# Layer 1's windowed attention: units of one head group against units of two, masked and reduced in one instruction, weights divided after the product with V

## The chip, the cores and the metric

One core of a Trainium2 chip runs the whole program in one launch. TensorE (PE) multiplies into PSUM, eight banks of 512 fp32 columns; VectorE (DVE) and ScalarE (ACT) read PSUM and SBUF; GpSimd (POOL) and SyncE (SP) prepare and fetch weights. The metric is device microseconds of an execution.

## The reference, cut to what matters

The program is a two-layer block (512 tokens, 256 context tokens, width 1024) followed by a second block. The change touches the attention of layer 1: 16 query heads of 64 in 4 key-value groups, blocks of 128 queries, each seeing the key blocks within a distance of 128 and all context keys, and a sink per head that enters the softmax's sum only.

```
q = apply_rope(q, cos, sin) * scale; k = apply_rope(k, cos, sin)
mask = (|q_pos - k_pos| <= 128) & (0 <= k_pos < length)
def attend_block(q_blk, k_blk, v_blk, m):
    s_loc = where(m, einsum('bqhgd,bshd->bhgqs', q_blk, k_blk), NEG_INF)
    s_ctx = einsum('bqhgd,bchd->bhgqc', q_blk, kc)
    p = sink_softmax(concatenate([s_loc, s_ctx]), sink)
    return (einsum('bhgqs,bshd->bqhgd', p[..., :384], v_blk)
            + einsum('bhgqc,bchd->bqhgd', p[..., 384:], vc))
y = out @ w_o
```

## The kernel before

Each engine has its own program, written in order by hand; semaphores tie them together, and no scheduler moves anything. Wide products run as three fp32r products (high and low halves of weights and activations, lines 539 to 541). Products inside the attention are plain fp32; each is two passes in the trace.

The queries lie as `qT`, the keys as `kT`, two heads to a tile, one on partitions 0 to 63, the other on 64 to 127. A unit is one block of 128 queries and one key-value group (four heads), 16 units in all. Units of the first and last block have 2 x 128 local and 256 context columns (512); those of the two middle blocks 3 x 128 + 256 (640). The loop at line 749 runs 18 iterations; iteration n scores unit n and finishes unit n - 2:

- PE: context scores of four heads (line 764), local scores (line 769), transposes of unit n - 2's weights (`turn`, line 656), up to three steps of the modulation work left over from layer 0's feed-forward (lines 615 to 624), and per key block the product of V with the transposed weights into partitions 0 to 63 of bank 7 (`apply`, line 668).
- DVE: adds the mask to the local scores (line 1997), takes the maximum of two heads at a time (line 1802), the sink and the negation (1806 to 1810), one over the sum (1820, 1822), multiplies the weights by it (1829), copies every other transposed block out of PSUM (1846), and subtracts the rounded result (1852).
- ACT: copies the context scores out of PSUM (1307), exponentials with a running sum (1152; its sum shows as a small extra instruction), the other transposed blocks (1168), and the rounded result (1174).

The masks arrive by DMA from ACT's queue (line 1274), before the projections of layer 1; PE waits for them there (line 728). After the attention comes the product with `w_o`.

## Time and profile before

| | us |
|---|---|
| median of 3 runs (lowest, highest) | 3213.95 (3212.33, 3214.91) |
| the profiled execution | 3215.39 |
| its span, first to last instruction | 3213.9 |
| TensorE busy in it | 2908.6 (90%) |
| VectorE, ScalarE, GpSimd busy | 1276.9, 1124.4, 1043.9 |
| mean granted TensorE clock | 0.918 of full speed |

The span is 1.5 us shorter than its execution. The granted clock has two levels, 1.2 and 2.4 GHz; 0.50 in a stretch is the first, 1.00 the second. A row with "x8" merges eight instructions; its duration runs from the first start to the last end, and ends of TensorE's instructions are modelled. "<-" names what released an engine that had sat idle.

### The profile page before, as it was taken

How to read it: one execution, taken by the hardware profiler on the slowest of the kernel's cores; microseconds unless marked ns; L12 is line 12 of the kernel's file. 1: busy time of each engine (PE TensorE's matmuls, PEld its weight loads, DVE VectorE, ACT ScalarE, POOL GpSimd, SP SyncE). 2: the span in 40 equal slices, each digit the busy share in tenths (PEclk: the TensorE clock that was granted, in tenths of full speed). 3: DMA queues.
4: the chain of work that ended last, by engine and by line, in shares of the span. 5: the costliest groups of instructions: out<-in, count | busy, mean ns of one | idle time of the engine just before them, and what ended most of it. 6: DMA issues, size and time to landing. Idle time of an engine off the chain costs nothing.

```text
span 3213.9 us, 33099 instructions
## 1 busy us (share of the span) xinstructions
PE 2908.6 (90%) x13284; PEld 2302.5 (72%) x13284; DVE 1276.9 (40%) x2067; ACT 1124.4 (35%) x1726; POOL 1043.9 (32%) x447
## 2 busy tenths in 40 slices
PE   5977899999999888989999989997789899889997
PEld 4866778888888764437888867786655478778885
DVE  5785343223222445654322333423544521251324
ACT  4212433223223324443333334641234432343422
POOL 3433534334333223003444432230111034334442
PEclk7988899999999988889999989986778999989998
DMA  5322322222222212002333231122011023323231
GB/s 194 99 92 66 111 66 92 86 73 92 79 81 77 70 49 76 20 0 79 99 99 99 85 101 63 55 75 67 27 37 33 14 76 99 115 68 103 92 99 65
DMA packets 72282, 246.74 MB, mean 77 GB/s; under 512 B 8129, under 2 KB 8769, under 8 KB 72129
## 3 DMA queue, kind: packets, MB, share of 16 engines
q1 hardware_dynamic: 64944, 228.78, 22.2%
q10 hardware_dynamic: 7184, 15.84, 1.4%
q8 instruction: 106, 1.74, 0.2%
q14 instruction: 48, 0.39, 0.0%
HBM read 240.40 MB, written 4.19 MB: 76 GB/s over the span
## 4 chain that ended last, share of the span: by engine, by line
PE 78%; DVE 11%; ACT 6%; issue 2%; DMA 2%; POOL 1%; ACTq 0%; DVEq 0%; SPq 0%
PE psum L539 19%; PE psum L540 19%; PE psum L541 19%; PE psum L668 3%; DVE conv L1885 2%; DVE scratch L1750 2%; PE psum L656 2%; ACT scores L1152 1%; DVE small L1802 1%; PE psum L615 1%; PE psum L569 1%; PE psum L571 1%; PE psum L570 1%; PE psum L616 1%; POOL w_lo L2358 1%
## 5 line engine op out<-in xcount | busy, mean ns | idle before, releaser
L2358 POOL TENSOR_TENSOR w_lo<-w_raw,w_hi 128x1024 fp32r<-128x1024 f32 (+2 forms) x443 | 1043.7, 2363 | 2137.2 <-ACT w_hi L1050 2136.7
L539 PE MATMUL psum<-h_hi,w_hi 128*128 128x512 f32 (+1 forms) x2128 | 792.8, 373 | 22.9 <-DVE psum L1898 19.5
L540 PE MATMUL psum<-h_lo,w_hi 128*128 128x512 f32 (+1 forms) x2128 | 784.5, 369 | 0.0
L541 PE MATMUL psum<-h_hi,w_lo 128*128 128x512 f32 (+1 forms) x2128 | 784.3, 369 | 0.0
L1050 ACT CAST w_hi<-w_raw 128x1024 fp32r<-128x1024 f32 (+2 forms) x451 | 456.5, 1016 | 384.9 <-PE psum L541 251.1
L1750 DVE SCALAR_TENSOR_TENSOR scratch<-psum,params,scratch 128x511 f32<-128x511 f32 (+3 forms) x400 | 268.2, 689 | 575.3 <-ACT scratch L1117 531.1
L539 PEld LDWEIGHTS psum<-h_hi,w_hi 128*128 128x128 f32 x2128 | 406.8, 191 | 97.3 <-DVE psum L1898 21.2
L540 PEld LDWEIGHTS psum<-h_lo,w_hi 128*128 128x128 f32 x2128 | 406.5, 191 | 69.3 <-issue 1.9
L541 PEld LDWEIGHTS psum<-h_hi,w_lo 128*128 128x128 f32 x2128 | 405.6, 191 | 66.7
L539 PE MATMUL psum<-g_hi,w_hi 128*128 128x512 f32 (+1 forms) x704 | 257.1, 365 | 3.1 <-DVE g_lo L1774 3.1
L540 PE MATMUL psum<-g_lo,w_hi 128*128 128x512 f32 (+1 forms) x704 | 256.9, 365 | 0.0
L541 PE MATMUL psum<-g_hi,w_lo 128*128 128x512 f32 (+1 forms) x704 | 256.5, 364 | 0.0
L1117 ACT ACTIVATE scratch<-psum,params 128x512 f32<-128x512 f32 (+1 forms) x132 | 104.5, 791 | 421.0 <-PE psum L541 402.3
L1787 DVE SCALAR_TENSOR_TENSOR xall<-psum,mod,xall 128x512 f32<-128x512 f32 x96 | 60.6, 659 | 321.4 <-PE psum L541 309.3
L539 PEld LDWEIGHTS psum<-g_hi,w_hi 128*128 128x128 f32 x704 | 134.2, 191 | 25.5 <-ACT g_hi L1130 3.9
L540 PEld LDWEIGHTS psum<-g_lo,w_hi 128*128 128x128 f32 x704 | 133.9, 190 | 21.1
L541 PEld LDWEIGHTS psum<-g_hi,w_lo 128*128 128x128 f32 x704 | 133.6, 190 | 21.1
L615 PE MATMUL psum<-w_hi,cond_w 128*128 128x512 f32 x192 | 96.2, 501 | 47.5 <-POOL w_lo L2358 23.1
L1885 DVE SCALAR_TENSOR_TENSOR conv<-psum,params,conv 128x798 f32<-128x798 f32 x120 | 125.7, 1048 | 3.8
L616 PE MATMUL psum<-w_lo,cond_w 128*128 128x512 f32 x192 | 91.7, 477 | 0.0
L615 PEld LDWEIGHTS psum<-w_hi,cond_w 128*128 128x128 f32 x192 | 44.6, 232 | 65.5 <-issue 54.4
L668 PE MATMUL psum<-scratch,v_tok 128*64 128x512 f32 x144 | 83.2, 678 | 5.7 <-ACT scratch L1168 3.4
(344 smaller groups left out, 3650.8 us busy)
## 6 DMA issues: line engine op xcount, KB each, us to landing
w_raw<-in_up SPq DMA_DIRECT2D x132, 512.0 KB, 3.5
w_raw<-in_mod SPq DMA_DIRECT2D x96, 512.0 KB, 3.5
w_raw<-in_down SPq DMA_DIRECT2D x48, 512.0 KB, 3.5
w_raw<-in_gate SPq DMA_DIRECT2D x24, 512.0 KB, 3.5
w_raw<-in_in_ab SPq DMA_DIRECT2D x20, 512.0 KB, 3.5
w_raw<-in_down_end SPq DMA_DIRECT2D x24, 384.0 KB, 3.1
w_raw<-in_xbc SPq DMA_DIRECT2D x16, 512.0 KB, 3.4
w_raw<-in_qk SPq DMA_DIRECT2D x10, 512.0 KB, 3.5
```

What stands on the lines that cost most here:

```text
L539: T.matmul(to, hi[:, k, :], a_hi, start=k == 0, stop=False)
L540: T.matmul(to, hi[:, k, :], a_lo, start=False, stop=False)
L541: ins = T.matmul(to, lo[:, k, :], a_hi, start=False, stop=k == kt - 1)
L615: T.matmul(dst, cw[:, 2 * g + k, :], hi[:, k, :], start=g == 0 and k == 0, stop=False)
L616: ins = T.matmul(dst, cw[:, 2 * g + k, :], lo[:, k, :], start=False, stop=g == 3 and k == 1)
L656: ins = T.transpose(dst[0:n, h * P:(h + 1) * P], u.s[:, h, c0:c0 + n], ident)
L668: T.matmul(o, v, pt[0:n, :], start=u.first and j == 0, stop=u.last and j == len(u.keys) - 1).then_inc(*applied.tick((u.tag, u.n, j)))
L1050: S.copy(w_hi[i % NHALF][:, 0:size], raw[i % NRAW][:, 0:size]).then_inc(*weight_hi.tick(i))
L1117: S.activation(scratch[slot][:, 0:width], ps(key, 2)[:, 0:width], ACT.Identity, scale=param(conv_w, (base * 3 + centre) * 44 + tile), **bi ...
L1750: V.scalar_tensor_tensor(dst[:, to], src[:, of], tap, dst[:, to], ALU.mult, ALU.add).then_inc(*tapped.tick(key if last else (key, shift, who),
L1885: V.scalar_tensor_tensor(conv[:, t, :], u_padded[:, j:j + CW], param("conv_b", j * 4 + t), conv[:, t, :], ALU.mult, ALU.add).then_inc(*tap ...
L2358: G.tensor_tensor(w_lo[q][:, 0:size], raw[i % NRAW][:, 0:size], f32(w_hi[q][:, 0:size]), ALU.subtract).then_inc(*weight_lo.tick(i))
```

## The change: what it does

A unit is now one block of 128 queries and a pair of groups, the one on the lower and the one on the upper partitions: 8 units, 9 iterations; iteration n scores unit n and finishes unit n - 1.

- Per head of the pair, the scores of both groups are written alternately, lower group into banks 0 and 1, upper group into banks 2 and 3, context and local columns next to each other.
- One DVE instruction per head and group adds a mask that now spans all columns and takes the maximum (line 2055 of the new file); a small one per head combines it with the sink (2060). The mask table has 896 columns for 384.
- Weights are transposed as they leave the exponential, both groups' blocks into banks 4 and 5; ACT copies the lower group's block, DVE the upper group's.
- The products with V go to partitions 0 to 63 and 64 to 127 of bank 7.
- The division comes last: PE spreads one over the sums over partitions (`window_factors`, 8 products of 128 columns into bank 4), ACT copies them, DVE multiplies bank 7 in place, ACT rounds, DVE subtracts.
- Up to one modulation step follows each second head, from the first iteration on.

The added lines (those of the later sparse attention, whose helpers lose a case, left out):

```diff
...
+    rows = [place(f"scores{i}", 640) for i in range(12)]
+    rows += [place(f"scores{i}", 640, at=h_at + 8 * KD * TX + 2560 * (i - 12)) for i in range(12, 16)]
+    window = place("window", 7 * P)
+    smalls = [place(f"small{i}", 40) for i in range(2)]
+    neg_sinks = place("neg_sinks", 16)
...
+        for gp in range(NKV // 2):
...
+            u.n, u.blk, u.gp, u.tag = len(window_units), blk, gp, "win"
...
+            local = (u.near[0] * BLK, len(u.near) * BLK)
+            context = (TX, TC)
...
+            u.spans = [context, local] if blk == NBLK - 1 else [local, context]
+            u.L = local[1] + TC
+            u.mask = window[:, 0:u.L] if blk == NBLK - 1 else window[:, (2 + (blk == 0)) * BLK:(2 + (blk == 0)) * BLK + u.L]
+            u.at = 128 if u.L > 512 else 0
+            blocks = [t // BLK + i for t, n in u.spans for i in range(n // BLK)]
+            u.keys = [[v_tok[:, b, (2 * gp + side) * HD:(2 * gp + side + 1) * HD] for b in blocks] for side in range(2)]
+            u.blocks = len(blocks)
+            u.s = [[rows[8 * (u.n % 2) + 4 * side + i][:, 0:u.L] for i in range(4)] for side in range(2)]
+            u.turn0 = sum(v.blocks for v in window_units)
...
+    def window_slot(u, j, side):
+        return 2 * ((u.turn0 + j) % 2) + side
...
+    def window_before(u, j):
...
+        p = u.turn0 + j - 2
+        if p < 0:
+            return None
+        v = next(v for v in window_units if v.turn0 <= p < v.turn0 + v.blocks)
+        return ("win", v.n, p - v.turn0)
...
+    def window_small(u):
...
+        return (smalls[u.n % 2][:, 8 * i:8 * i + 8] for i in range(5))
...
+    def both_groups(ap):
...
+        return ap.rearrange("p (s i) -> p i s", s=2)
...
+        def window_scores(u, i):
+            dsts = [take(("win_s", u.n, i, side), 2, at=2 * side) for side in range(2)]
+            at = u.at
+            for t0, n in u.spans:
+                for side in range(2):
+                    on = slice(side * HD, (side + 1) * HD)
+                    ins = T.matmul(dsts[side][:, at:at + n], qT[on, 4 * u.gp + i, u.blk * BLK:(u.blk + 1) * BLK],
+                                   kT[on, u.gp, t0:t0 + n], start=True, stop=True)
+                at += n
+            ins.then_inc(*scored.tick(("win", u.n, i)))
...
+        def window_turn(u, j):
+            for side in range(2):
+                dst = take(("win_pt", u.n, j, side), at=4 + side)
+                pe.wait_ge(*exped["win", u.n, 3, side])
+                for i in range(4):
+                    ins = T.transpose(dst[:, i * P:(i + 1) * P], u.s[side][i][:, j * BLK:(j + 1) * BLK], ident)
+                ins.then_inc(*turned.tick(("win", u.n, j, side)))
...
+        def window_apply(u, j):
+            if j == 0:
+                take(("win_o", u.n), at=7)
+            pe.wait_ge(*evacuated["win_pt", u.n, j])
+            pe.wait_ge(*copied["win_pt", u.n, j])
+            for side in range(2):
+                o = psum[side * HD:(side + 1) * HD, 7 * 512:8 * 512]
+                ins = T.matmul(o, u.keys[side][j], scratch[window_slot(u, j, side)][:, 0:512], start=j == 0,
+                               stop=j == u.blocks - 1)
+            ins.then_inc(*applied.tick(("win", u.n, j)))
...
+        def window_factors(u):
...
+            _, _, _, rec, _ = window_small(u)
+            dst = take(("win_f", u.n), at=4)
+            pe.wait_ge(*softened["win_rec", u.n])
+            for i in range(4):
+                for side in range(2):
+                    ins = T.matmul(dst[side * HD:(side + 1) * HD, i * P:(i + 1) * P],
+                                   rec[:, 2 * i + side:2 * i + side + 1].broadcast_to([P, HD]), ident,
+                                   start=True, stop=True)
+            ins.then_inc(*spread.tick(("win", u.n)))
...
+        for n in range(len(window_units) + 1):
...
+            behind = window_units[n - 1] if n else None
+            for i in range(4):
+                if u:
+                    window_scores(u, i)
+                if behind:
+                    window_turn(behind, i)
+                    if i:
+                        window_apply(behind, i - 1)
+                if i % 2:
+                    steps(mod_work)
...
+                for j in range(4, behind.blocks):
+                    window_turn(behind, j)
+                    window_apply(behind, j - 1)
+                window_factors(behind)
+                window_apply(behind, behind.blocks - 1)
...
+        def window_copy(u, j):
+            before = window_before(u, j)
+            act.wait_ge(*turned["win", u.n, j, 0])
+            if before:
+                act.wait_ge(*applied[before])
+            S.copy(scratch[window_slot(u, j, 0)][:, 0:512], ps(("win_pt", u.n, j, 0))
+                   ).then_inc(*evacuated.tick(("win_pt", u.n, j), bank=("win_pt", u.n, j, 0)))
...
+        for n in range(len(window_units) + 1):
...
+            behind = window_units[n - 1] if n else None
...
+                _, _, _, _, snk = window_small(behind)
+                act.wait_ge(*softened["win_sink", n - 1])
+                S.activation(snk, snk, ACT.Exp).then_inc(*exped.tick(("win_sink", n - 1)))
+            for i in range(4):
+                if behind:
+                    window_copy(behind, i)
+                    if i == 3:
+                        for j in range(4, behind.blocks):
+                            window_copy(behind, j)
...
+                    _, neg, tot, _, _ = window_small(u)
+                    act.wait_ge(*softened["win_neg", n, i])
+                    for side in range(2):
+                        c = 2 * i + side
+                        S.activation(u.s[side][i], u.s[side][i], ACT.Exp, bias=neg[:, c:c + 1],
+                                     accum_out=tot[:, c:c + 1]).then_inc(*exped.tick(("win", n, i, side)))
+                if i % 2:
+                    steps(mod_work)
...
+                act.wait_ge(*spread["win", n - 1])
+                S.copy(scratch[4][:, 0:512], ps(("win_f", n - 1))
+                       ).then_inc(*evacuated.tick(("win_f", n - 1), bank=("win_f", n - 1)))
+                act.wait_ge(*combined["win", n - 1])
+                base, blk = 4 * behind.gp, behind.blk
+                S.copy(at_hi[:, base:base + 4, blk * BLK:(blk + 1) * BLK], ps(("win_o", n - 1)).rearrange("p (h q) -> p h q", q=P)
+                       ).then_inc(*hi_made.tick(("win", n - 1), *([("at", k) for k in range(KD)] if not u else [])))
...
+        act.wait_ge(*applied["win", len(window_units) - 1, 3])
...
+        dve.wait_ge(*combined["qk", 7])
+        V.tensor_scalar(neg_sinks, param("sinks", 0, 16), -1.0, None, ALU.mult).then_inc(*softened.tick("neg_sinks"))
...
+        def window_copy(u, j):
+            before = window_before(u, j)
+            dve.wait_ge(*turned["win", u.n, j, 1])
+            if before:
+                dve.wait_ge(*applied[before])
+            V.tensor_copy(scratch[window_slot(u, j, 1)][:, 0:512], ps(("win_pt", u.n, j, 1))
+                          ).then_inc(*copied.tick(("win_pt", u.n, j), bank=("win_pt", u.n, j, 1)))
...
+        for n in range(len(window_units) + 1):
...
+            behind = window_units[n - 1] if n else None
+            for i in range(4):
+                if u:
+                    mx, neg, _, _, snk = window_small(u)
+                    if n >= 2:
+                        last = window_units[n - 2].blocks - 1
+                        dve.wait_ge(*turned["win", n - 2, last, 1])
+                    dve.wait_ge(*scored["win", n, i])
+                    for side in range(2):
+                        c = 2 * i + side
+                        V.tensor_tensor_reduce(u.s[side][i], ps(("win_s", n, i, side), 2)[:, u.at:u.at + u.L], u.mask, 1.0, LOWEST,
+                                               ALU.add, ALU.max, mx[:, c:c + 1]
+                                               ).then_inc(*masked.tick(("win", n, i, side), bank=("win_s", n, i, side)))
+                    dve.wait_ge(*masked["win", n, i, 1])
+                    dve.wait_ge(*softened["neg_sinks"])
+                    V.scalar_tensor_tensor(neg[:, 2 * i:2 * i + 2], mx[:, 2 * i:2 * i + 2], -1.0,
+                                           both_groups(neg_sinks[:, 8 * u.gp:8 * u.gp + 8])[:, i, :], ALU.mult, ALU.min
+                                           ).then_inc(*softened.tick(("win_neg", n, i)))
+                if behind:
+                    window_copy(behind, i)
+                    if i == 1:
+                        _, _, tot, rec, snk = window_small(behind)
+                        dve.wait_ge(*exped["win", n - 1, 3, 1])
+                        dve.wait_ge(*exped["win_sink", n - 1])
+                        V.tensor_tensor(tot, tot, snk, ALU.add).then_inc(*softened.tick(("win_sum", n - 1)))
+                        dve.wait_ge(*softened["win_sum", n - 1])
+                        V.reciprocal(rec, tot).then_inc(*softened.tick(("win_rec", n - 1)))
+                if i % 2:
+                    steps(mod_work)
...
+                _, neg, _, _, snk = window_small(u)
+                dve.wait_ge(*softened["win_neg", n, 3])
+                V.tensor_tensor(snk.rearrange("p (i s) -> p i s", s=2), neg.rearrange("p (i s) -> p i s", s=2),
+                                both_groups(param("sinks", 8 * u.gp, 8)), ALU.add
+                                ).then_inc(*softened.tick(("win_sink", n)))
...
+                for j in range(4, behind.blocks):
+                    window_copy(behind, j)
+                o = ps(("win_o", n - 1))
+                dve.wait_ge(*evacuated["win_f", n - 1])
+                dve.wait_ge(*applied["win", n - 1, behind.blocks - 1])
+                V.tensor_tensor(o, o, scratch[4][:, 0:512], ALU.mult).then_inc(*combined.tick(("win", n - 1)))
+                base, at = 4 * behind.gp, slice(behind.blk * BLK, (behind.blk + 1) * BLK)
+                dve.wait_ge(*hi_made["win", n - 1])
+                V.tensor_tensor(at_lo[:, base:base + 4, at], o.rearrange("p (h q) -> p h q", q=P),
+                                f32(at_hi[:, base:base + 4, at]), ALU.subtract
+                                ).then_inc(*lo_made.tick(("win", n - 1), *([("at", k) for k in range(KD)] if not u else []),
+                                                         bank=("win_o", n - 1)))
...
+    w = np.zeros((P, 7 * P))
+    w[:, 256:384][r[None, :] < r[:, None]] = NEG
+    w[:, 512:640][r[None, :] > r[:, None]] = NEG
...
```

PE in the row, before: a unit of 640 columns (`kT` and `qT` give scores, `scores0_70` is a unit's weights, `scratch` holds a transposed block).
```order
L764 MATMUL psum<-kT_65,qT_64 128x256 x4
L769 MATMUL psum<-kT_65,qT_64 128x384 x2
L656 MATMUL psum<-consts,scores0_70 128x128 x4
L769 MATMUL psum<-kT_65,qT_64 128x384 x2
L656 MATMUL psum<-consts,scores0_70 128x128 x4
L668 MATMUL psum<-scratch1,v_tok_66 64x512
L656 MATMUL psum<-consts,scores0_70 128x128 x4
L668 MATMUL psum<-scratch2,v_tok_66 64x512
L656 MATMUL psum<-consts,scores0_70 128x128 x4
```
PE in the row, after: the third head of an iteration that scores a unit of 640 columns and finishes one of 512.
```order
L775 MATMUL psum<-kT_65,qT_64 128x384 x2
L775 MATMUL psum<-kT_65,qT_64 128x256 x2
L785 MATMUL psum<-consts,scores8_78 128x128
L785 MATMUL psum<-consts,scores9_79 128x128
L785 MATMUL psum<-consts,scores10_80 128x128
L785 MATMUL psum<-consts,scores11_81 128x128
L785 MATMUL psum<-consts,scores12_82 128x128
L785 MATMUL psum<-consts,scores13_83 128x128
L785 MATMUL psum<-consts,scores14_84 128x128
L785 MATMUL psum<-consts,scores15_85 128x128
L795 MATMUL psum<-scratch2,v_tok_66 64x512
L795 MATMUL psum<-scratch3,v_tok_66 64x512
```
Before, a unit's scores stand together and one group's block is turned and applied at a time; after, a head's scores of two groups, eight transposes and two products alternate.

DVE before: mask to negated maximum of one unit, with copies and the division of the unit ahead of it.
```order
L1997 TENSOR_TENSOR scores2_72<-psum,window_73 128x384 x4
L1846 COPY scratch2<-psum 128x512
L1820 TENSOR_TENSOR small1_75<-small1_75 128x4
L1822 RECIPROCAL small1_75<-small1_75 128x4
L1829 TENSOR_SCALAR scores1_71<-scores1_71,small1_75 128x640 x4
L1846 COPY scratch4<-psum 128x512
L1802 TENSOR_REDUCE small2_76<-scores2_72 128x2 x2
L1806 TENSOR_TENSOR small2_76<-small2_76,params 128x4
L1808 TENSOR_SCALAR small2_76<-small2_76 128x4
L1810 TENSOR_TENSOR small2_76<-params,small2_76 128x4
```
DVE after: one head of both groups (a pass over 640 columns and a one-column row for its maximum, twice), and a block's copy.
```order
L2055 ISA scores2_72,small0_87<-psum,window_86 128x640
L2055 ISA small0_87 128x1
L2055 ISA scores6_76,small0_87<-psum,window_86 128x640
L2055 ISA small0_87 128x1
L2060 SCALAR_TENSOR_TENSOR small0_87<-small0_87,neg_sinks_89 128x2
L2040 COPY scratch1<-psum 128x512
```
Mask and maximum have become one pass of all columns, the multiplications of the weights are gone, and each head's pass stands behind the copy of the block before it.

DVE after, at the end of an iteration:
```order
L2040 COPY scratch3<-psum 128x512
L2077 TENSOR_TENSOR small0_87<-small0_87,params 128x8
L2086 TENSOR_TENSOR psum<-psum,scratch4 128x512
L2089 TENSOR_TENSOR at_lo_91<-psum,at_hi_90 128x4x128
L2055 ISA scores8_78,small1_88<-psum,window_86 128x640
L2055 ISA small1_88 128x1
L2055 ISA scores12_82,small1_88<-psum,window_86 128x640
```
The multiplication in PSUM and the subtraction now stand between the last copy of a unit and the first mask of the next.

## Rows read from the trace of the kernel before

**Rows 1.** The page: busy time by engine; engines of the chain that ended last.
```profile
PE 2908.6 (90%) x13284; PEld 2302.5 (72%) x13284; DVE 1276.9 (40%) x2067; ACT 1124.4 (35%) x1726; POOL 1043.9 (32%) x447
...
PE 78%; DVE 11%; ACT 6%; issue 2%; DMA 2%; POOL 1%; ACTq 0%; DVEq 0%; SPq 0%
```

**Rows 2.** Windows: length; busy us of PE, PEld, DVE, ACT, POOL; PEclk, DMA share, GB/s.
```profile
1177.60:1443.00 265.40, 236.72 (x780) 120.36 (x780) 147.97 (x292) 116.94 (x253) 35.19 (x15) 0.85 0.10 30
```

**Rows 3.** Timeline of TensorE, one unit: start us, us, engine, line, count.
```profile
1355.82 1.99 PE L764 MATMUL psum<-kT,qT 64*128 64x256 f32 x8
1357.65 1.45 PE L769 MATMUL psum<-kT,qT 64*128 64x384 f32 x4
1359.03 0.66 PE L656 MATMUL psum<-consts,scores 128*128 128x128 f32 x4
1359.62 0.91 PE L769 MATMUL psum<-kT,qT 64*128 64x384 f32 x2
...
1367.18 1.93 PE L668 MATMUL psum<-scratch,v_tok 128*64 128x512 f32 x4
1369.04 1.99 PE L764 MATMUL psum<-kT,qT 64*128 64x256 f32 x8
```

**Rows 4.** The chain of waits in order of time, two units of 512 columns.
```profile
1382.74 2.35 DVE small L1802 x2
...
1394.79 2.35 DVE small L1802 x2
```

**Rows 5.** Timeline of TensorE, modulation products at the full clock.
```profile
1204.12 0.39 PE L615 MATMUL psum<-w_hi,cond_w 128*128 128x512 f32 x1
...
1204.35 0.40 PE L616 MATMUL psum<-w_lo,cond_w 128*128 128x512 f32 x1
```

**Rows 6.** Groups by line and shape in the stretch: busy us, mean ns | idle before.
```profile
L624 PE MATMUL psum<-consts,mod_row 4*128 4x2 f32 x32 | 5.8, 300 | 1.3 <-ACT mod_row L1094 1.3
```

**Rows 7.** Timeline of TensorE, end of unit 0 (L769) and start of unit 1 (L764).
```profile
1180.60 0.79 PE L764 MATMUL psum<-kT,qT 64*128 64x256 f32 x1
...
1181.02 0.63 PE L769 MATMUL psum<-kT,qT 64*128 64x256 f32 x1
...
1181.19 0.63 PE L764 MATMUL psum<-kT,qT 64*128 64x256 f32 x1
...
1181.45 0.63 PE L769 MATMUL psum<-kT,qT 64*128 64x256 f32 x1
```

**Rows 8.** Groups by line and shape in the stretch, DVE and ACT.
```profile
L1152 ACT ACTIVATE scores<-scores,small 128x640 f32<-128x640 f32 x32 | 26.1, 816 | 0.1
...
L1168 ACT COPY scratch<-psum 128x512 f32<-128x512 f32 x40 | 23.3, 583 | 69.3 <-PE psum L656 69.3
L1802 DVE TENSOR_REDUCE small<-scores 128x2 f32<-128x1280 f32 x16 | 22.9, 1475 | 0.0
...
L1846 DVE COPY scratch<-psum 128x512 f32<-128x512 f32 x32 | 22.1, 691 | 43.6 <-PE psum L656 43.5
...
L1997 DVE TENSOR_TENSOR scores<-psum,window 128x384 f32<-128x384 f32 x32 | 17.4, 555 | 19.7 <-PE psum L769 19.4
```

**Rows 9.** The page's costliest groups: a longer VectorE pass from PSUM.
```profile
L1885 DVE SCALAR_TENSOR_TENSOR conv<-psum,params,conv 128x798 f32<-128x798 f32 x120 | 125.7, 1048 | 3.8
```

**Rows 10.** Timeline of VectorE, a small operation.
```profile
1295.44 0.17 DVE L1808 TENSOR_SCALAR small<-small 128x4 f32<-128x4 f32 x1
```

**Rows 11.** Windows at the low and at the full clock, columns as in Rows 2.
```profile
1180.00:1188.00 8.00, 7.79 (x22) 5.77 (x21) 5.70 (x13) 2.19 (x5) 0.00 (x0) 0.50 0.00 0
1364.00:1372.00 8.00, 8.00 (x31) 4.02 (x31) 5.93 (x11) 3.37 (x7) 0.00 (x0) 1.00 0.01 3
```

**Rows 12.** Timeline: issue of the mask table, and TensorE's first product behind it.
```profile
1067.73 0.45 ACTq L1274 DMA_DIRECT2D window<-in_consts  x1
...
1076.70 0.77 PE L582 MATMUL psum<-h_hi,w_hi 128*128 128x512 f32 x1 [2.15 <-ACT h_hi L1075]
```

**Rows 13.** The page's DMA issues: count, KB each, us to landing.
```profile
w_raw<-in_qk SPq DMA_DIRECT2D x10, 512.0 KB, 3.5
```

More of the change, by code:

```diff
@@ L21 @@
 NEG = -1e30
+LOWEST = -3e38
 FF = 2816
@@ L256, in build @@
     cos_t, sin_t = (place(n, TX, at=rope_at + 4 * (P + i * TX)) for i, n in enumerate(("cos", "sin")))
-    rows = [place(f"scores{i}", 4 * 640) for i in range(3)]
-    window = place("window", 384)
-    smalls = [place(f"small{i}", 32) for i in range(3)]
+    rows = [place(f"scores{i}", 640) for i in range(12)]
[3 more added lines that the diff above has]
+    neg_sinks = place("neg_sinks", 16)
     at_hi = tiles(place("at_hi", KD * TX, F32R, at=h_at), TX)
@@ L456, in small_of @@
     def small_of(u):
-        return (u.small[:, 4 * i:4 * i + 4] for i in range(5))
+        return (u.small[:, 4 * i:4 * i + 4] for i in range(4))
     def turn_event(u, j):
@@ L488, in pt_slot @@
     def pt_slot(u, j):
-        return (u.turn0 + j) % (5 if u.tag == "win" else 3)
+        return (u.turn0 + j) % 3
     def pt_before(u, j):
-        units = window_units if u.tag == "win" else sparse_units
-        p = u.turn0 + j - (5 if u.tag == "win" else 3)
+        p = u.turn0 + j - 3
         if p < 0:
             return None
-        v = next(v for v in units if v.turn0 <= p < v.turn0 + len(v.keys))
+        v = next(v for v in sparse_units if v.turn0 <= p < v.turn0 + len(v.keys))
         return (v.tag, v.n, p - v.turn0)
+    def window_slot(u, j, side):
[10 more added lines that the diff above has]
+        return ap.rearrange("p (s i) -> p i s", s=2)
     def scan_slot(c, i):
@@ L1855, in o_of @@
         def o_of(u):
-            return (u.tag, u.n if u.tag == "win" else u.n - 2)
+            return (u.tag, u.n - 2)
         V.memset(mean_ones, 1.0 / D).then_inc(*cleared.tick("mean_ones"))
```

122 lines of the change are left out of this document (7 added, 115 removed).

## The prediction

> **What bounds the kernel now.** I read the page first: 90% of the span is TensorE (PE) time and 78% of the chain that ended last is PE work [rows 1]. So a change pays if it shortens PE's queue, or a wait in front of it, in the stretch where it acts. That stretch is the local attention of layer 1, 1177.6 to 1443.0: 265.4 us, PE busy for 236.7 of them, VectorE (DVE) 148.0, ScalarE (ACT) 116.9, and a mean granted clock of 0.85 [rows 2]. DVE and ACT have room there; PE has almost none.
>
> The timeline then gives PE's prices at the full clock, start to start [rows 3]. Eight passes of 64x256 (an fp32 product is two passes) take 1357.65 - 1355.82 = 1.83, 0.229 each. Four of 64x384 take 1.38, 0.345 each. Four transposes take 0.59. Four passes of 128x512 in the product with V take 1369.04 - 1367.18 = 1.86, 0.465 each. One unit of 640 columns is 1369.04 - 1355.82 = 13.22; one of 512 columns is 1394.79 - 1382.74 = 12.05 [rows 4]. Sixteen units, eight of each kind, are 202. The modulation work put between them is 15 steps of four products at 0.235 (1204.12 to 1204.35), 14 us [rows 5], and about 5 for its small turns (5.8 in line 624's row [rows 6], part of it at the low clock). Together 221; divided by the clock of 0.85 that is 260, against 265.4 measured. So "full-clock sum divided by granted clock" describes this stretch to 2%, and I use it for the changed one.
>
> **Scores of two groups side by side.** Each head now issues its context and local products alternately for the group on partitions 0-63 and the one on 64-127. Whether these overlap decides the most. Before already does it once by chance: unit 0 (lower half) is followed at once by unit 1 (upper half). There a line 769 pass starts at 1181.02 and 1181.45, a line 764 pass at 1180.60 and 1181.19 [rows 7]. Each line keeps a pass per 0.43, its own pace at half clock, while the other runs. So two row halves run fully beside each other, and the scores of a head cost, for both groups, 2 x 0.229 + 2 x 0.345 = 1.15, with 0.1 for the change of bank 1.25 (1.0 at 512 columns), where two groups in line took 2.3.
>
> Line 764's pass at 1180.60 starts ahead of line 769 passes that stand before it in the program [rows 7]. The Trainium skill (TensorE: Matmul & The Clock Gate, Part 3) says that products start and end strictly in program order; the trace disagrees. By that rule only the second pass of one side would lie beside the first of the other; that is the second rival below.
>
> **Products with V and factors.** Both groups' products go to the two halves of bank 7, from two column halves of the array. No row shows this overlap. Bounds: full overlap 2 x 0.465 = 0.95 per key block, none 1.9. I take 0.95, because the nearest row, the two row halves, overlaps fully; the upper end is a rival. The 36 key blocks (four iterations of five, four of four) then cost 34 instead of 67. The new factor product, 16 short passes in two halves, is priced by the transposes: 8 x 0.59 / 4, about 1.1, or 2.2 without overlap, eight times. The transposes stay 288 in number; a block of both groups is 2 x 0.59 = 1.2.
>
> The same page of the Trainium skill (Part 3, the table of measured speedups) gives 2.38 for three column tiles, so by estimate 1.6 for two: 1.2 us per block, and a time about 11 us above my forecast. No row here shows it.
>
> **VectorE and ScalarE.** Removed per pair of units: mask addition (0.555 each, eight), maximum (1.475 each, four), the normalising multiplications, and on ACT the context copies [rows 8]. Added: mask and maximum in one pass. It appears as two instructions in the order, the pass and a one-column row. Pass: between 0.555 at 384 columns and 1.048 at 798 columns [rows 8, 9] 640 columns give 0.86, 512 give 0.71. The small row: 0.17 as other small operations [rows 10]. So 1.0 and 0.87. Bounds: 0.86 with the second hidden; above, the two old instructions together, 0.555 + 0.74 = 1.29; I stay near the streaming rows. Per iteration DVE then has 8 x 1.0 + 5 x 0.69 + three long tails and small ones, about 14 us; ACT 8 x 0.82 + 7 x 0.58 and casts, about 13 [rows 8]. Both are under the PE sum below, but score banks are single: the scores of head i+1 wait for DVE to drain head i. That loop is 1.25 + 2 x 1.0 + 0.1 = 3.4 us, PE's own step (scores 1.25, turn 1.2, product 0.95) is 3.4 too. Nothing is hidden deep; DVE is just covered.
>
> **New waits.** After a pair's last product, DVE multiplies in PSUM (0.69), ACT rounds (0.58), DVE subtracts (0.69), and only then comes the next pair's head 0 (2.0). Queued behind that multiplication on DVE are the masks, and PE's head 1 waits for them. PE has scores and a turn in between: its first step lasts 4.2 instead of 2.4. The turn of a fifth block waits 0.9 for DVE's copy of the fourth.
>
> **Sum.** An iteration that scores 640 and finishes 640 columns: 4.2 + 3 x 3.4 + 0.9 + 1.2 + tail (0.95 + 1.1 + 0.95) = 19.5, where two units took 26.4. The nine iterations: first (scores only, paced by DVE, at half clock as [rows 11] shows just after the start: 4 x (2.0 + 1.74 + 0.1)) 15.4; then 14.4, 16.4, three of 19.5, 18.5, 15.4, and the last without scores 12.5: 135.5. Modulation 19, two steps of it inside the first iteration: 17. (135.5 + 17) / 0.85 + 15.4 = 195, so the stretch loses 70.6 us. Before the stretch, the mask table is 256 KB larger; its DMA is issued at 1067.73, PE first needs it at 1076.70, and 512 KB land in 3.5 [rows 12, 13]: nothing. Behind it everything moves up alike. The profiled span of 3213.9 belongs to a run of 3215.4, 1.4 above the median of 3213.95; from the median, 3143 us.
>
> **The rivals.**
> - Column halves do not overlap: products +0.93 x 36, factors +1.1 x 8, less the 3.6 of waits they cover: +39 before the clock, (152.5 + 39) / 0.85 + 15.4 = 241, time 3189. For it: every product with V so far went to one half, and both sides read all 128 partitions of their weights. Against: the row halves.
> - Half overlap by program order: products +0.465 x 36, factors +1, scores +0.34 x 16 and +0.23 x 16: +27, 227, time 3175. Against: [rows 7]. It is the rule of the Trainium skill named above, worked out with this kernel's rows.
> - The mask-and-maximum pass takes two cycles of its columns, near 2.0 and 1.7: the DVE loop becomes 5.4 and 4.6, +64, time 3207. At 1.29 it is only +12 (3155). For it: no such instruction in the trace. Against: every DVE row here streams at about 1.2 ns per column.
> - Slower: the granted clock stays at its low level (1.2 GHz). From 1180 to 1188 PE was busy 7.79 of 8 us with 64-row products alone and stayed at 0.50; from 1364 to 1372, in a mixture with transposes and products with V, it had 1.00 [rows 11]. With every PE term doubled and the DVE chains kept, an iteration of 19.5 becomes 33, the nine with modulation 269, the stretch 284.5, time 3233. It decides from a mean clock of about 0.55. Against: the new steps mix the three kinds of work every 3.4 us, and their scores fill both halves. Almost as slow, 3235, would be no overlap of either kind (+72 and 7 in the first iteration): [rows 7] speaks against it.
>
> **How the numbers follow.** Forecast 0.62 (its own range 3112, with the clock at 1.00, where the stretch is 163.5, to 3170); columns without overlap or with half of it 0.20; the slow DVE pass 0.06, half of that too small to tell; low clock 0.07 and no overlap 0.03, slower; the rest, 0.02, no change. A measurement tells about 0.2% (6.4 us) from nothing. Faster 0.62 + 0.20 + 0.03 = 0.85, same 0.05, slower 0.10. The range runs from full clock to column products one after the other with a somewhat dearer DVE pass: 3112 to 3200.
>
> **What would show it.** Right (line numbers of the changed kernel): line 775 passes of both sides starting in pairs, a head's scores over in about 1.2; line 795 taking 0.95 per block; the pass of line 2055 near 0.86; iterations near 19 to 20 in the middle and a stretch of 180 to 210. Wrong: line 795 at 1.9 (columns in line); DVE the last releaser of line 775 in every head with gaps over 0.5 us (DVE bound); PEclk under 0.7 after the first 30 us. Outside the stretch, a change of more than 5 us would mean that something I priced at nothing was not.

## The result, and the profile after

| | changed kernel | kernel before, same runs |
|---|---|---|
| median, us | 3113.44 | 3214.14 |
| lowest to highest | 3105.09 to 3116.39 | |
| ratio, 95% interval | 0.9682 (0.9669 to 0.9694) | |
| profiled execution, span | 3105.09, 3103.6 | 3215.39, 3213.9 |

The change gives 101 us; measured again beside other kernels (e9) it gave 107, 3107.47 and a ratio of 0.9664 (0.9651 to 0.9676). The direction was forecast, the size was not: 3143 was predicted; 3113 lies just inside the low end of the range, 3112, and 3107 under it.

On the page of the changed kernel, against [rows 1], TensorE loses 101 us of busy time and keeps its share of the span. VectorE is busy 58 us less:

```profile
PE 2807.6 (90%) x13412; PEld 2259.9 (73%) x13412; DVE 1219.0 (39%) x2016; ACT 1107.5 (36%) x1682; POOL 1048.0 (34%) x447
...
PE 81%; DVE 11%; ACT 5%; DMA 2%; issue 1%; POOL 1%; ACTq 0%; DVEq 0%; SPq 0%
```

The next view is the windows of the attention (columns as in [rows 2]): the whole stretch, its first iteration, which only scores, and the rest.

```profile
1175.90:1336.50 160.60, 142.30 (x908) 84.35 (x908) 92.30 (x241) 97.84 (x208) 35.48 (x15) 0.97 0.16 50
1175.90:1188.35 12.45, 9.07 (x41) 5.64 (x41) 5.96 (x21) 5.50 (x13) 2.38 (x1) 0.73 0.00 0
1188.35:1336.50 148.15, 133.23 (x868) 78.70 (x868) 86.35 (x221) 92.33 (x195) 33.10 (x14) 0.99 0.17 54
```

265.4 us of [rows 2] became 160.6, nearly the whole change: of the 110.3 us between the two profiled spans 104.8 lie in the stretch, 1.7 ahead of it and 3.8 behind it. (The profiled run of the changed kernel is the fastest of its four, so this difference is larger than the 101 between the medians.) The clock of the stretch rose from 0.85 to 0.97; behind the first 12 us it is 0.99.

The timeline of TensorE in the middle (start us, us, engine, line, count; in brackets the idle time before and its releaser) answers to [rows 3]:

```profile
1234.29 1.08 PE L795 MATMUL psum<-scratch,v_tok 128*64 128x512 f32 x4
1235.29 1.35 PE L775 MATMUL psum<-kT,qT 64*128 64x384 f32 x8
1236.57 1.09 PE L785 MATMUL psum<-consts,scores 128*128 128x128 f32 x8
1237.59 1.08 PE L795 MATMUL psum<-scratch,v_tok 128*64 128x512 f32 x4
...
1241.00 1.04 PE L785 MATMUL psum<-consts,scores 128*128 128x128 f32 x8
1241.97 1.08 PE L795 MATMUL psum<-scratch,v_tok 128*64 128x512 f32 x4
1242.88 1.04 PE L806 MATMUL psum<-consts,small 128*64 128x128 f32 x16
1243.75 1.03 PE L795 MATMUL psum<-scratch,v_tok 128*64 128x512 f32 x4
1244.71 1.35 PE L775 MATMUL psum<-kT,qT 64*128 64x384 f32 x8
1245.99 1.09 PE L785 MATMUL psum<-consts,scores 128*128 128x128 f32 x8
1248.98 1.35 PE L775 MATMUL psum<-kT,qT 64*128 64x384 f32 x8 [1.90 <-DVE small L2055]
```

Start to start: the scores of a head for both groups 1236.57 - 1235.29 = 1.28, eight transposes 1.02, the products with V of a block for both groups 0.91 to 1.00 (1242.88 - 1241.97, 1235.29 - 1234.29), the factors 1243.75 - 1242.88 = 0.87. The 1.90 of idle time is the wait of head 1.

What that wait hangs on stands in the timeline of VectorE behind the last product:

```profile
1245.30 0.70 DVE L2086 TENSOR_TENSOR psum<-psum,scratch 128x512 f32<-128x512 f32 x1 [2.54 <-ACT scratch L1378]
1246.66 0.69 DVE L2089 TENSOR_TENSOR at_lo<-psum,at_hi 128x512 fp32r<-128x512 f32 x1 [0.65 <-ACT at_hi L1382]
1247.27 0.81 DVE L2055 CUSTOM_DVE_ANT_0 scores<-psum,window 128x640 f32<-128x640 f32 x1
1248.00 0.08 DVE L2055 DVE_READ_ACCUMULATOR2_ANT small<- 128x1 f32 x1
1248.00 0.82 DVE L2055 CUSTOM_DVE_ANT_0 scores<-psum,window 128x640 f32<-128x640 f32 x1
```

The masks of head 0 stand behind the tail (2086, 2089), although PE finished their scores at about 1246.0. The pass and its one-column row take 0.73 from one to the next. By line and shape (busy us, mean ns, idle before), the new pass and ACT's exponentials, to compare with [rows 8]:

```profile
L1372 ACT ACTIVATE scores<-scores,small 128x640 f32<-128x640 f32 x32 | 26.3, 824 | 14.8 <-DVE small L2060 14.8
L2055 DVE CUSTOM_DVE_ANT_0 scores<-psum,window 128x640 f32<-128x640 f32 x32 | 25.1, 821 | 10.8 <-PE psum L775 10.8
...
L2055 DVE CUSTOM_DVE_ANT_0 scores<-psum,window 128x512 f32<-128x512 f32 x32 | 20.8, 688 | 17.4 <-PE psum L775 17.4
```

The mask additions and maxima of [rows 8] (17.4 + 22.9, and 13.3 + 18.7 for the units of 512 columns) make 72.3 us; the new pass makes 25.1 + 20.8 = 45.9, and VectorE's whole stretch fell from 148 to 92 us.

### The profile page after: what moved, and what is told of

It reads as the page before. It is cut to its first block, busy times and chain, and to the rows that moved or that the text cites. A ratio compares the mean times of both kernels' runs of the same rounds, so it can differ in the third digit from the quotient of the medians.

```text
span 3103.6 us, 33288 instructions
## 1 busy us (share of the span) xinstructions
PE 2807.6 (90%) x13412; PEld 2259.9 (73%) x13412; DVE 1219.0 (39%) x2016; ACT 1107.5 (36%) x1682; POOL 1048.0 (34%) x447
## 4 chain that ended last, share of the span: by engine, by line
PE 81%; DVE 11%; ACT 5%; DMA 2%; issue 1%; POOL 1%; ACTq 0%; DVEq 0%; SPq 0%
PE psum L559 20%; PE psum L560 20%; PE psum L561 20%; DVE conv L1929 2%; DVE scratch L1805 2%; PE psum L688 2%; PE psum L635 1%; PE psum L589 1%; PE psum L591 1%; PE psum L590 1%; PE psum L602 1%; PE psum L775 1%; PE psum L603 1%; PE psum L636 1%; PE psum L1054 1%
## 5 line engine op out<-in xcount | busy, mean ns | idle before, releaser
L559 PE MATMUL psum<-h_hi,w_hi 128*128 128x512 f32 (+1 forms) x2128 | 792.3, 372 | 22.7 <-DVE psum L1942 19.5
L636 PE MATMUL psum<-w_lo,cond_w 128*128 128x512 f32 x192 | 85.1, 443 | 0.0
L602 PE MATMUL psum<-h_hi,w_hi 128*128 128x512 f32 (+1 forms) x144 | 58.7, 418 | 18.6 <-ACT h_hi L1130 14.9
```

The costliest lines, as they stand in the source:

```text
L559: T.matmul(to, hi[:, k, :], a_hi, start=k == 0, stop=False)
L602: T.matmul(dst[:, t0:t0 + n], hi[:, k, :], a_hi[:, t0:t0 + n], start=k == 0, stop=False)
L636: ins = T.matmul(dst, cw[:, 2 * g + k, :], lo[:, k, :], start=False, stop=g == 3 and k == 1)
```

## The experiments

In three sets; each kernel is compared with the kernel before in the same set (medians 3214.2, 3215.4, 3214.7). "Under before" below is that difference. The changed kernel is 101 under before in its own runs (the table above), 107 in the third set, so differences of a few us between sets say nothing, and a loss of gain is given against both.

**e1 and e2: what held the clock at 0.85 before.** The kernel before, with one edit each:

```diff
-                keys = kT[u.on, u.g // 2, :]
+                keys = kT[:, u.g // 2, :]
...
-                queries = [qT[u.on, u.base + i, ...
+                queries = [qT[:, u.base + i, ...
```

> The kernel before, with the score products of the windowed attention taken over all 128 partitions of keys and queries instead of one group's 64 (the scores are then sums of two groups; everything else, and the length of every product, is as before). The changed kernel ran its stretch at a mean granted clock of 0.97 where I had taken 0.85 over. Theory A (what the products fill): the stretch of before is granted less because its score products use half of the array's rows; then here the clock of the stretch rises from 0.85 to 0.93 or more, the stretch shrinks from 265 to about 221 / 0.94 = 235 us, and the kernel takes about 3184. Theory B (idle gaps and long phases of one kind in PE's queue): order and waits are unchanged, so the clock stays near 0.85 and the time within 5 us of 3214.

Measured: 3198.12, ratio 0.9949 (0.9935 to 0.9964). The windows of e1, up to 1206 and from there:

```profile
1177.90:1206.00 28.10, 18.70 (x69) 14.57 (x70) 11.98 (x29) 14.29 (x30) 4.45 (x2) 0.86 0.03 11
1206.00:1428.40 222.40, 190.94 (x712) 98.68 (x712) 136.40 (x264) 102.95 (x223) 30.57 (x14) 0.95 0.10 35
```

and the same of the kernel before:

```profile
1177.60:1206.00 28.40, 25.08 (x70) 17.58 (x70) 13.10 (x30) 14.42 (x30) 5.15 (x3) 0.58 0.06 19
1206.00:1443.00 237.00, 211.64 (x711) 102.78 (x710) 134.87 (x263) 102.53 (x223) 30.04 (x13) 0.88 0.10 31
```

With the same count of score products, but over all 128 partitions, the clock rises from 0.58 to 0.86 at the start and from 0.88 to 0.95 behind it, and the stretch falls from 265.4 to 250.5. Theory A has the sign and half of the size (16 us of the 30 expected): PE's busy time falls by 27 us, but 12 of them come back as idle time. PE's waits for ACT's copies of the context scores grew from 13.9 to 21.5 us (before, then e1):

```profile
PE psum L769 <- ACT scores L1307: 13.9, 13, 2.3
PE psum L769 <- ACT scores L1307: 21.5, 14, 2.6
```

e2 adds to e1 that the products with V take 128 columns.

> As e1, and the products with V also use 128 columns of weights (both groups' values) and write all 128 partitions of their bank, of which the wrong half is unused; same number and length of products. Theory A: clock of the stretch 0.95 or more, stretch about 221 / 0.96 = 230 us, kernel about 3179, a few us under e1. Theory B: 0.85 and 3214 within 5 us. If e1 shows nothing and this shows the rise, the columns count and the rows do not.

Measured: 3198.66, 0.9949 (0.9933 to 0.9966), the stretch 252.3 at 0.90. The columns add nothing.

**e12: the columns alone.** The kernel before, its products with V over 128 columns of values:

```diff
-            vs = [v_tok[:, b, g * HD:(g + 1) * HD] for b in u.near + [4, 5]]
+            vs = [v_tok[:, b, (g // 2) * P:(g // 2 + 1) * P] for b in u.near + [4, 5]]
...
-            o = psum[0:HD, 7 * 512:8 * 512]
+            o = psum[0:P if u.tag == "win" else HD, 7 * 512:8 * 512]
```

> The kernel before with its products with V taken over the 128 columns of two groups' values into 128 partitions, one of them the group's own; only the half that belongs to the group is read, so the output is unchanged, and each of these products fills the array where it filled half its columns. Theory A (half-filled rows, that is the scores, hold the clock down, half-filled columns do not): 3214 within 5, the clock of the stretch 0.85 within 0.03. Theory B (any half-filled product holds it down): as with the scores over all rows, 10 to 20 less, near 3198, the clock 0.90 to 0.95.

One thing in this expectation does not hold: the half that is read is a group's own for even groups only, for odd ones it is their neighbour's, so the output does change. The work has the described size. Measured: 3211.18, 0.9990 (0.9981 to 0.9998). Theory A: the clock of the stretch is 0.82, at its start 0.52.

```profile
1177.80:1206.00 28.20, 24.87 (x61) 17.68 (x62) 12.32 (x28) 13.02 (x29) 2.66 (x2) 0.52 0.00 0
1206.00:1444.00 238.00, 206.49 (x720) 118.82 (x719) 135.91 (x264) 104.56 (x225) 32.58 (x14) 0.86 0.10 34
```

Up to about 1205 the kernel before has no products with V, so the second line is the one that tells: 0.86 against 0.88. So of the half-filled products it is the scores (half the rows) whose filling raised the clock, not the products with V (half the columns).

**e3 and e4: the scores of the changed kernel without their overlap.** In e3, PE waits between the two groups:

```diff
-            for t0, n in u.spans:
-                for side in range(2):
+            for side in range(2):
...
+                for t0, n in u.spans:
...
+                if side == 0:
+                    ins.then_inc(*sided.tick(("win", u.n, i)))
+                    pe.wait_ge(*sided["win", u.n, i])
```

> The changed kernel, but a head's two groups are scored one after the other: PE waits for the end of the lower group's products before it issues the upper group's. This undoes the overlap of the two row halves and leaves the array half filled, as before. Both theories: the scores cost +1.1 us per head at 640 columns and +0.85 at 512, hidden for head 0 of seven iterations, so +24 us, and 32 waits of about 0.2, +6. Theory A: the clock of the stretch also falls, from 0.97 to 0.90 or less, another 12 to 20 us: 3155 to 3165. Theory B: clock 0.96 or more, 3143.

Measured: 3158.43, 0.9824 (0.9809 to 0.9839), 56 under before: 45 to 51 of the gain is gone. In e4 the products stay alternating, but each takes all 128 partitions, so that none can lie beside another and each fills the array:

```diff
-                    on = slice(side * HD, (side + 1) * HD)
+                    on = slice(0, P)
```

> The changed kernel, but every score product of either group runs over all 128 partitions (scores are then sums of two groups), so the two groups' products cannot lie beside each other, and each fills the array. Both theories: +24 us as in e3 without its waits, 3137. Theory A: clock of the stretch 0.96 or more, against a lower one in e3, so that e3 is slower than this by 18 us or more. Theory B: same clock in both, e3 slower by its waits alone, about 6 us. If it costs nothing, the row halves never overlapped.

Measured: 3131.82, 0.9738 (0.9724 to 0.9753), 82 under before: 18 to 25 of the gain is gone. Both have the scores in line; they differ in waits and in the clock. The windows of e3:

```profile
1178.30:1213.00 34.70, 31.36 (x69) 18.79 (x70) 9.22 (x31) 10.07 (x24) 4.68 (x2) 0.50 0.10 31
1213.00:1386.00 173.00, 163.04 (x841) 92.67 (x839) 79.42 (x211) 88.81 (x184) 30.61 (x13) 0.98 0.12 40
```

and of e4:

```profile
1176.00:1190.00 14.00, 9.99 (x35) 7.60 (x36) 6.45 (x17) 3.99 (x10) 2.35 (x1) 0.88 0.00 0
1190.00:1356.00 166.00, 154.57 (x875) 102.16 (x873) 85.64 (x225) 94.94 (x199) 33.05 (x14) 1.00 0.15 48
```

e3 runs its first 35 us at 0.50, which loses it, by estimate, half of the 31.4 us in which PE is busy there, some 16. Behind that the waits make a head of 640 columns 2.67 from its first start to the transposes (line 790), where e4, which has no such wait, has 2.25:

```profile
1262.88 2.74 PE L777 MATMUL psum<-kT,qT 64*128 64x384 f32 x8
1265.55 1.09 PE L790 MATMUL psum<-consts,scores 128*128 128x128 f32 x8
```

```profile
1246.37 2.42 PE L775 MATMUL psum<-kT,qT 128*128 128x384 f32 x8
1248.62 1.04 PE L785 MATMUL psum<-consts,scores 128*128 128x128 f32 x8
```

e3 came out as Theory A had it, e4 5 us under what was expected. But e3's mean clock of 0.90 is not a level that the stretch holds: it is a start at 0.50 and the rest at 0.98, with the scores still half-filled and in line.

**e5 and e6: the products with V without their overlap.** e5 waits between the two groups, as e3 does; e6 takes both over 128 columns:

```diff
-                o = psum[side * HD:(side + 1) * HD, 7 * 512:8 * 512]
-                ins = T.matmul(o, u.keys[side][j], ...
+                o = psum[:, 7 * 512:8 * 512]
+                ins = T.matmul(o, u.both[j], ...
```

> The changed kernel with one edit: PE waits for the end of one group's product with V before it issues the other group's, in each of the 36 key blocks of a pair; the output is unchanged. Theory A (column halves overlap fully in the changed kernel, as its 0.95 per block says): a block costs 2 x 0.465 = 0.93 more at best 0.47 less than that is not possible, so 0.93 for the second product, and some 0.3 for the wait (the same edit on the scores cost 45 us in 32 heads, 1.4 each, of which 1.15 is work): 36 x 1.2 = 43, less about 4 of waits for DVE that it covers, near 3150 (3142 to 3162). Theory B (the two sides stood in line already, and the gain came from elsewhere): only the waits, 36 x 0.3 = 11, near 3124. Clock: if the clock follows what fills the array, these halves of columns in line bring it down from 0.97 to about 0.90, as the scores in line did; if only the row halves matter, it stays at 0.97 to 1.00.

> The changed kernel with each of the two products with V of a block taken over all 128 columns (the values of both groups) into all 128 partitions of bank 7, so that no two of them can lie beside each other and each fills the array; the sums there are those of both groups' weights, not the reference's. Theory A (overlap of column halves is worth its 0.93 per block and nothing of the clock hangs on the columns): 36 x 0.93 = 33 less about 4 covered, near 3141, the stretch near 190 at a clock of 0.97 to 1.00. Theory B (no overlap in the changed kernel): 3113. Beside the run with the columns in line: a difference of more than 11 (the waits) is the clock's.

Measured: e5 3146.34, 0.9788 (0.9772 to 0.9803), 69 under before (32 to 38 of the gain is gone); e6 3132.78, 0.9745 (0.9731 to 0.9760), 83 under before (18 to 25 gone). A block of both groups, start to start, takes 2.13 in e5 and 1.81 in e6:

```profile
1241.66 2.20 PE L796 MATMUL psum<-scratch,v_tok 128*64 128x512 f32 x4
1243.79 0.50 PE L636 MATMUL psum<-w_hi,cond_w 128*128 128x512 f32 x1
```

```profile
1245.72 1.88 PE L796 MATMUL psum<-scratch,v_tok 128*128 128x512 f32 x4
1247.53 1.05 PE L645 MATMUL psum<-consts,mod_row 4*128 4x2 f32 x8
```

Theory A in both: the column halves do overlap in the changed kernel, worth about 0.85 a block. e6 lost 8 us less than expected; why was not run. e5 bears on the clock from the other side: with its products with V in line and waiting, but with the scores side by side, it has 1.00 from 1190 on:

```profile
1177.40:1190.00 12.60, 9.59 (x38) 5.87 (x39) 5.73 (x17) 4.43 (x10) 2.35 (x1) 0.62 0.00 0
1190.00:1374.90 184.90, 168.98 (x872) 85.48 (x870) 85.25 (x225) 95.01 (x199) 32.95 (x14) 1.00 0.14 43
```

**e11: both in line.** The edits of e3 and e5 together.

> The changed kernel with PE waiting between the two groups' scores of a head and between their products with V of a block, so that nothing of two groups lies beside each other but the factors; the output is unchanged. What is then left of the gain is that of the pairs alone (mask and maximum in one pass, weights normalised last, fewer waits). Theory A (the two costs add): 3113 + 45 + 34 = 3192, 22 under the kernel before, with the clock at 0.50 from about 1180 to 1215 as with the scores alone in line, and near 1.00 behind it. Theory B (with both in line the mixture of work is that of the kernel before and the clock in the middle falls to its 0.85 again): the stretch of some 240 at 0.9 becomes 265 or more, 3215 or above. Theory C (waits and work cover each other): under 3180.

Measured: 3193.9, 0.9932 (0.9921 to 0.9943), 21 under before. Theory A to within 2 us; B and C are out.

```profile
1179.00:1213.00 34.00, 30.62 (x73) 18.61 (x74) 9.96 (x34) 11.01 (x26) 4.68 (x2) 0.53 0.11 31
1213.00:1422.00 209.00, 197.15 (x836) 98.31 (x835) 80.96 (x208) 88.57 (x183) 30.54 (x13) 0.99 0.10 33
```

So with both in line 86 of the 107 us (against e9) are gone and 21 are left. The 86 are not the two overlaps alone: the waits that e3 and e5 add are in them too, by estimate from the rows above 0.42 in each of 32 heads and 0.32 in each of 36 blocks, some 25 us in all, and so is the start at 0.53, by estimate half of its 30.6 busy us, some 15, which the kernel before has as well (0.58). e4 and e6, which have neither, lose 18 to 25 each. What mask and maximum in one pass, the late division and the new order give is therefore at least the 21, and the runs don't say how much more.

From 1213 on this kernel has scores of half the rows, products with V of half the columns and nothing side by side but the factors, yet 0.99 where the kernel before had 0.88. It idles less there: 12 of 209 us against 25 of 237.

**e7: mask and maximum apart.**

```diff
-                        V.tensor_tensor_reduce(u.s[side][i], ps(...), u.mask, 1.0, LOWEST, ALU.add, ALU.max, mx[:, c:c + 1]
+                        V.tensor_tensor(u.s[side][i], ps(...), u.mask, ALU.add
...
+                        V.tensor_reduce(mx[:, c:c + 1], u.s[side][i], AX.X, ALU.max
```

> The changed kernel with the mask addition and the maximum as two DVE instructions again, the addition reading PSUM and the maximum SBUF, both groups' additions first; the output is unchanged. DVE: per head 2 x (0.70 + 0.74) = 2.9 in place of 2 x 0.78 at 640 columns, 1.3 more, with eight pairs of four heads 43 us of DVE. Theory A (DVE's pass stands in PE's loop: the head's scores wait for the banks that DVE drains): the banks are free after the additions alone, a little earlier than now, so the next scores do not wait longer, but ACT's exponentials do, and then the turns: DVE per iteration rises from 10 to 15.5 of 20, still under PE's sum; the fifth part of the 43 shows, +5 to +15, 3118 to 3128. Theory B (DVE has no room left, as the waits of line 775 for the pass, 14 us, may say): all of it shows, +30 to +43, 3143 to 3156. Theory C (nothing shows): 3113.

Measured: 3128.64, 0.9731 (0.9717 to 0.9746), 87 under before: 14 to 20 us lost, just over the upper end of A (3128). The two instructions cost as much each as the one they replace (0.82):

```profile
L2055 DVE TENSOR_TENSOR scores<-psum,window 128x640 f32<-128x640 f32 x32 | 24.7, 813 | 1.7 <-PE psum L775 1.7
L2060 DVE TENSOR_REDUCE small<-scores 128x1 f32<-128x640 f32 x32 | 24.5, 806 | 0.0
```

The stretch grows by 18.3 us:

```profile
1177.60:1356.50 178.90, 150.12 (x908) 87.29 (x908) 136.28 (x241) 96.39 (x208) 35.36 (x15) 0.94 0.15 45
```

Of these, 7.8 are busy time of PE (150.1 against 142.3) at a clock of 0.94 against 0.97, and 10.5 idle time. That is what the one pass is worth in the changed kernel; whether it would be as much with both overlaps undone, and so make up the 21 us that e11 left, was not run.

**e8, e9 and e10: the wait of head 1.** The next pair's head 0 is scored ahead of the factors on PE, and its masks stand ahead of the tail on DVE:

```diff
+            if after:
+                window_scores(after, 0)
             if behind:
...
```

> The changed kernel in another order: the next pair's head 0 is scored on PE ahead of the factors, and its masks stand on DVE ahead of the tail's division, so that head 1's scores no longer wait behind it; the output is unchanged. Theory A (the wait of 1.9 for DVE in each of eight iterations is PE time lost): -1.0 to -1.9 in each, 8 to 13 in all, near 3102. Theory B (the tail chain of DVE and ACT that ends with the low part must be over before the next product with V can take bank 7, so that what is won at head 1 is lost there): -3 to +3, 3110 to 3116.

Measured: 3103.37, 0.9657 (0.9641 to 0.9674), 112 under before. Since the changed kernel had been measured in another set, both ran once more side by side.

> The changed kernel, unedited, as the standard for the three runs beside it: 3111 to 3116 expected from its four runs so far (3105 to 3116).

> The order with the next pair's head 0 scored early, once more and beside the changed kernel. Theory A (the wait at head 1 was PE time lost, 8 to 13 us by the estimate before, and about 10 between the medians of two jobs): 8 to 12 us under the changed kernel of the same job, its middle iterations about 1 shorter each. Theory B (the 10 us lie between two jobs, not between two kernels): within 3 us of it.

Measured: 3107.47 (3105.59 to 3110.62) for the changed kernel, 4 under what was expected, and 3106.02 (3103.18 to 3108.69) for the early order, within 3 of it, as Theory B had it. Yet the stretch is shorter in each profile, 154.7 and 154.3 against 160.6 and 161.1, and the waits show where: the changed kernel's, and below it those of e10.

```profile
PE psum L775 <- DVE small L2055: 14.0, 10, 1.9
...
PE psum L785 <- ACT scratch L1351: 1.1, 1, 1.1
```

```profile
PE psum L785 <- ACT scratch L1357: 4.3, 6, 1.1
PE psum L775 <- DVE small L2057: 3.7, 4, 1.5
```

10.3 us of waiting for the masks go; at the transposes 4.3 stand, where the changed kernel had 1.1. Of the 6 to 7 us between the stretches only 1.5 is seen between the medians, whose runs overlap. That the early order beats the changed kernel as a whole is therefore not shown; it beats the kernel before by 109.

## Why the prediction came out wrong: point by point

- **The clock: the step that failed.** The prediction took the sum of full-clock prices, 152.5, and divided it by the 0.85 of the kernel before: 179.4. It ran at 0.99 behind the first iteration, by which the same sum is 154.0. That alone is 25 of the 34 us between the forecast stretch of 195 and the 160.6 measured. The 0.85 was used as a constant of the stretch; e1, e3 and e11 show that it changes with the work in it. At the start, where nearly all products are scores, 64 rows in line ran at 0.50 to 0.58 (before, e3, e11, e12), 128 rows at 0.86 to 0.88 (e1, e4). The change puts two 64-row products beside each other, which the prediction even names as the reason against its low-clock rival, without drawing it for its own number.
- **The check behind it.** 221 / 0.85 = 260 against 265.4 looked like a law. At e1's 0.94 it gives 235, and 250.5 was measured, since PE then waits longer for ACT. The agreement was partly a coincidence. The low end of the range, a stretch of 163.5, is 152.5 at full clock and 11 for the first iteration; the sum has 15.4 there, and the prediction does not say where the 11 comes from.
- **The first iteration:** 15.4 was forecast, at half clock throughout; 12.45 was measured at a mean of 0.73. 3 us.
- **The other prices:** 154.0 against 148.15, 6 us. Two terms make up most of it. The wait of 0.9 for a fifth block's turn in four iterations, 3.6, is not there: in the rows above the fifth turn at 1241.00 has no idle time before it, since modulation products stand between, and PE's waits at line 785 sum to 1.1 in the whole stretch. The factors took 0.87, not 1.1, eight times.
- **Scores side by side,** 1.25 forecast, 1.28 measured; shown by e3 and e4. By the rule of the Trainium skill (TensorE: Matmul & The Clock Gate, Part 3) that products start and end strictly in program order, the prediction's second rival had 1.25 + 0.34 = 1.59 for a head of 640 columns; no head takes that at the full clock. The reading behind the 1.25 holds, though the rows shown for it do not give it: line 764's passes at 1180.60 and 1181.19 are 0.59 apart, not 0.43; only those behind them (1181.62, 1182.04) keep 0.43.
- **Products with V side by side:** 0.95 forecast from the row halves, 0.91 to 1.00 measured; shown by e5 and e6. The estimate of 1.2 a block from the same page's table of the Trainium skill was too dear.
- **Mask and maximum:** 0.86 and a small row of 0.17 forecast, 0.82 measured, with the small row (0.08) beside the next pass.
- **The first step's wait:** 4.2 forecast, 1248.98 - 1244.71 = 4.27 measured, and of the cause given; e8 and e10 took it away.
- **Outside the stretch,** the mask table included: nothing forecast. 2948.5 us there before became 2943.0, 5.5 less and so over the 5 that the prediction set as its sign; but the second profile of the changed kernel (e9) has 2948.0, so no change is shown.
- **The rivals** of columns or rows in line, of a DVE pass of double length and of a low clock all fell. What the list lacked was the other side of the clock: a clock that rises with the change was only the low end of the forecast's own range.

Still open in part is what lowers the clock in the middle of the kernel before, 0.88 from 1206 on. Scores over all rows raised it (e1), though PE idled more there than before (31 of 222 us against 25 of 237), and so did e11, with less idle time, another order and the scores as they were. The traces place the falls. Between 1206 and 1400 the five longest waits of PE for ACT's copies in the kernel before (1.32 to 2.28 us) are each followed within 2 us by a fall to 0.50 that lasts 3 to 10 us, the second of them so:

```profile
1238.12 1.65 PE L769 MATMUL psum<-kT,qT 64*128 64x384 f32 x2 [1.32 <-ACT scores L1307]
```

```profile
1238.00:1248.00 10.00, 8.87 (x22) 6.13 (x23) 0.72 (x2) 4.53 (x7) 4.82 (x3) 0.50 0.29 79
```

Behind e1's six longest of these waits (1.54 to 2.62) one such fall stands, behind e2's ten (1.34 to 2.77) six; behind the changed kernel's six waits for DVE (1.49 to 1.90) one, and one again in e9. e11 has no wait of PE over 1.05 behind its start, and no fall. So these falls stand behind waits, and less often where the scores behind them fill the rows. Neither alone decides, and no run here parts them further.

## What to carry to other kernels

The granted clock of a stretch was here a result of the work in it (0.85 before, 0.94 in e1, 0.97 after), not a property to carry over: where a change fills TensorE's rows or removes its idle time, work out the sum at the full clock too, and weigh which of the two the new stretch resembles. Two fp32 products on different halves of the array cost here about as much as one, by rows (1.28 against 2.25 in line, e4) and by columns (0.91 to 1.00 against 1.81, e6), so a head size of 64 is worth working off in pairs. A wait that an instruction meets because it stands behind another's tail on a third engine can be seen in the order before the run, and scoring one head early removed most of it here (14.0 to 3.7 us), though the medians do not show the gain.

## What the runs showed of the hardware that was not expected

- Column halves overlap as fully as row halves: 0.91 to 1.00 for both groups' products with V of a block, 1.81 with both over all columns (e6).
- Half-filled rows and half-filled columns differ in the clock: products with V in line over column halves left e5 at 1.00 from 1190 on, and filling their columns did not raise it in e12 (0.86 against 0.88); with its scores in line over row halves e3 ran its first 35 us at 0.50, and the mixed work behind them at 0.98.
- The addition with a running maximum from PSUM costs about as much as the addition alone: 821 against 813 ns at 640 columns.
- The same kernel's profiled runs differ by 5.5 us in span (3103.6, and 3109.1 in e9) with the stretch equal to 0.5 us: what a change of 6 us does is read from its stretch, not from the total.
